# Short attention: the combination of the two score maps divided between VectorE and GpSimd

## The chip, the cores and the metric

The kernel runs on one core of a Trainium2 chip. The metric is the time of one execution on the device in microseconds; a run of several executions gives a median. The profile shows one further execution, recorded by the hardware profiler: its engines are TensorE (PE, with its weight loads as PEld), VectorE (DVE), ScalarE (ACT), GpSimd (POOL) and the DMA queues, of which SyncE (SP) issues most.

## What is computed

Two sequences, of 512 and of 2048 tokens, pass through one hybrid layer: a recurrent mixer, a differential attention mixer, an output product and a gate. The change lies in the differential attention:

```python
def attend(args):
    qb, q0 = args                      # a block of 128 queries
    s = jnp.einsum('bqhmd,bkhmd->bhmqk', qb, k, preferred_element_type=f32)   # m: two maps
    ...
    s = s - slopes[None, :, None, None, None] * dist
    pr = jax.nn.softmax(s, axis=-1)
    att = pr[:, :, 0] - lam * pr[:, :, 1]
    return jnp.einsum('bhqk,bkhe->bqhe', att.astype(v.dtype), v)
```

There are 4 heads with two maps each. Every query block of every head takes two softmaxes over all keys, subtracts the second map from the first with a factor, and multiplies the result with the values.

## The kernel before

The program is a row of phases with a barrier between them. `attention_phase` runs twice: first as `at0` for the short sequence (512 tokens, `count` = 4 query blocks, `S` = 512), then as `at1` for the long one (2048 tokens, 16 blocks). The change touches the short one; the text calls it the short attention, and the other the long attention.

The work is cut into steps: step g is one query block and one head, blocks outermost, so the short attention has 16 steps, 0 to 15 (`LAST` = 16), and steps 8 to 15 belong to its last two query blocks. Each engine runs its own list of instructions in program order and waits for semaphores. In the short attention a step is made of these pieces:

- PE `scores(g)`: two products of 128 queries with 512 keys (map 0 and map 1, on the lower and upper 64 rows) into the PSUM tiles `at_g`.
- DVE `reduce(g)` (L2030): for each map, adds the distance term of `at_wide` to the scores and writes them to SBUF, with the row's extreme beside them: map 0 to `sc0[g % 4]` (`at_sca`, four buffers), map 1 to `sc1[g % 2]` (`at_scb`, two buffers).
- ACT `exp(g, m)` (L1968): the exponential of each map, with its row sums.
- DVE `combine(g)`: two small instructions (L2039, L2041) make the factor `cf`, then L2044 does `sc0 = sc1 * cf + sc0`. It counts the semaphore `att_done`.
- PE `turn(g)` (L2112): transposes the combined map; ACT copies it to `at_attT`.
- PE `values(g)` (L2126): the product with the values, in two halves.
- ACT `scaled(g)` (L1984), DVE `joined(g)` (L2050), POOL `summed(g)` (L1955): the two halves are scaled and added into the output tile `at_o`.

DVE's list is written out by hand. After `combine(0)` its pass g of the loop runs `reduce(g + 2)`, `combine(g + 1)`, `joined(g - 1)`. In passes 8 to 15 it also runs one piece of `following.distances` (L1707), an instruction with two inputs in SBUF which prepares the distance table of the long attention. PE's pass g is `turn(g)`, `values(g - 1)`, `scores(g + 3)`.

A constant `SHARED` says how many columns of a step DVE combines. In the long attention it is 1024 of 2048, and GpSimd does the rest in `combine_end` (L1946, L1948): one instruction multiplies the map 1 columns by `cf`, a second adds them to map 0. Each counts `att_pool`, so `att_pool` reaches 2g + 2 when step g is complete. In the short attention `SHARED` is `S`, so `combine_end` isn't called. The same test guards a wait of DVE at the start of `reduce`, since the buffer `sc1[g % 2]` was read by the combination two steps before:

```python
                if k == 0:
                    if g >= 2:
                        dve.wait_ge(s["att_done"], g - 1)
                        if SHARED < S:
                            dve.wait_ge(s["att_pool"], 2 * (g - 1))
```

Of the kernel before, what the change touches and what calls it, by code (L numbers as in the profile page):

```python
# [5 lines left out]
ALU = mybir.AluOpType  # L6
# [12 lines left out]
P = 128  # L19
# [1842 lines left out]
def attention_phase(nc, name, first, count, q_kT, o_tok, lam_d, ident, here, following, output):  # L1862


    S = count * P
# [4 lines left out]
    R = max(1, S // 1024)  # L1870
    BR = count // R
    t0 = first * P
    HD = DA_HEADS
    LAST = count * HD
    SHARED = 1024 if R == 2 else S
    with Phase(nc, name) as ph:
        kT, v, wide = here.kT, here.v, here.wide
        qz = [here.q0, ph.sb("qz1", [P, HD, P])]
        sc0 = [here.sc_room if output else ph.sb("sca0", [P, S])] + [ph.sb(f"sca{i}", [P, S]) for i in range(1, 4)]
        sc1 = [ph.sb(f"scb{i}", [P, S]) for i in range(2)]  # L1880
# [7 lines left out]
        cf = ph.sb("cf", [P, 2])  # L1888
# [6 lines left out]
        s = {n: ph.sem(n) for n in (  # L1895
            "const", "lam", "lam_exp", "q1", "sc_ready", "red", "exp_done", "half_evac", "att_step", "att_done", "att_pool",
            "tp_ready", "tp_evac", "pv_ready", "pv_evac", "o_done", "stored0", "stored1")}
# [7 lines left out]
        def scores_of(g, m):  # L1905
            return sc0[g % HD] if m == 0 else sc1[g % 2]

        def reduced(g, k, piece, m):
            return GP * g + 2 * (PIECES * k + piece) + m + 1
# [28 lines left out]
        def _(pool):  # L1938
# [3 lines left out]
            def combine_end(g):  # L1942
                i, h = g % 2, g % HD
                pool.wait_ge(s["att_step"], 2 * g + 2)
                pool.wait_ge(s["att_done"], g + 1)
                nc.gpsimd.tensor_scalar(sc1[i][:, SHARED:S], sc1[i][:, SHARED:S], cf[:, i:i + 1], 1.0, ALU.mult, ALU.mult).then_inc(s["att_pool"], 1)  # L1946
                pool.wait_ge(s["att_pool"], 2 * g + 1)
                nc.gpsimd.tensor_tensor(sc0[h][:, SHARED:S], sc0[h][:, SHARED:S], sc1[i][:, SHARED:S], ALU.add).then_inc(s["att_pool"], 1)  # L1948

# [7 lines left out]
            for g in range(LAST + 2):  # L1957
                if g < LAST and SHARED < S:
                    combine_end(g)
# [46 lines left out]
        @block.vector  # L2006
        def _(dve):
            first_steps = Steps(dve, output.s["first_step"], 0) if output else None

            def reduce(g, k):  # L2010
                n, h = g // HD, g % HD
                away = (count - 1 - n) * P
# [5 lines that stand above are left out]
                    if g == 0:  # L2018
                        dve.wait_ge(s["wide1"], 8)
                    if g >= HD:  # L2020
                        dve.wait_ge(s["tp_ready"], R * (g - HD + 1))
                for i in range(PIECES):
                    at, last = k * W + 512 * i, k == NG - 1 and i == PIECES - 1
                    for m in range(2):
                        dve.wait_ge(s["sc_ready"], reduced(g, k, i, m))
                        if k or i:
                            dve.wait_ge(s["red"], reduced(g, k, i, m) - 2)
                        elif g >= 2:
                            dve.wait_ge(s["exp_done"], 2 * (g - 2) + m + 1)
                        nc.vector.tensor_tensor_reduce(out=scores_of(g, m)[:, at:at + 512], in0=gb[m][:, 512 * i:512 * i + 512],  # L2030
                                                       in1=wide[:, away + at:away + at + 512], scale=-SLOPES[h],
                                                       scalar=mx[:, g % 2, m:m + 1] if k or i else 3e38, op0=ALU.add, op1=ALU.min,
                                                       accum_out=(nm if last else mx)[:, g % 2, m:m + 1]).then_inc(s["red"], 1)

            def combine(g, r):
                i, h = g % 2, g % HD
                if r == 0:
                    dve.wait_ge(s["exp_done"], 2 * g + 2)
                    nc.vector.reciprocal(ri[:, h, :], rs[:, i, :]).then_inc(s["att_step"], 1)  # L2039
                    dve.wait_ge(s["att_step"], 2 * g + 1)  # L2040
                    nc.vector.scalar_tensor_tensor(cf[:, i:i + 1], rs[:, i, 0:1], ri[:, h, 1:2], nlam[:, :], ALU.mult, ALU.mult).then_inc(s["att_step"], 1)  # L2041
                    dve.wait_ge(s["att_step"], 2 * g + 2)
                part = slice(BR * P * r, BR * P * r + BR * P)
                nc.vector.scalar_tensor_tensor(sc0[h][:, part], sc1[i][:, part], cf[:, i:i + 1], sc0[h][:, part], ALU.mult, ALU.add).then_inc(s["att_done"], 1)  # L2044

            def joined(g):
                dve.wait_ge(s["pv_ready"], g + 1)
                if g >= 2:
                    dve.wait_ge(s["o_done"], g - 1)
                nc.vector.tensor_scalar(o2[:, g % 2, :], pb[1][:, 0:P], ri[:, g % HD, 0:1], None, ALU.mult).then_inc(s["half_evac"], 1)  # L2050

            for g in range(2):
                for k in range(NG):
                    reduce(g, k)
            dve.wait_ge(s["const"], 16)
            nc.vector.tensor_tensor(lv[:, 0:4:2, :], lv[:, 0:4:2, :], lv[:, 1:4:2, :], ALU.mult).then_inc(s["lam"], 1)
            dve.wait_ge(s["lam"], 1)
            nc.vector.tensor_reduce(ls[:, 0:2], lv[:, 0:4:2, :], AX.X, ALU.add).then_inc(s["lam"], 1)
            dve.wait_ge(s["lam"], 2)
            dve.sem_inc(s["lam"], 1)  # L2060
            dve.wait_ge(s["lam_exp"], 1)
            nc.vector.tensor_tensor(nlam[:, :], ls[:, 3:4], ls[:, 2:3], ALU.subtract).then_inc(s["lam"], 1)
            dve.wait_ge(s["lam"], 4)
            nc.vector.tensor_scalar(nlam[:, :], nlam[:, :], -LAM_INIT, None, ALU.add).then_inc(s["lam"], 1)
            dve.wait_ge(s["lam"], 5)
            combine(0, 0)
            for g in range(LAST):
                n, h = g // HD, g % HD
                more, two = g + 1 < LAST, g + 2 < LAST
                if two:  # L2070
                    reduce(g + 2, 0)
                if more:
                    combine(g + 1, 0)
                if two and NG == 2:
                    reduce(g + 2, 1)
                if g:
                    joined(g - 1)
                if following and n >= count - 2:
                    following.distances(dve, (n - count + 2) * HD + h)
                if output and n >= count - 4:  # L2080
                    output.vector_part(dve, first_steps, (n - count + 4) * HD + h, s["tp_ready"], R * (HD * n + 1))
            joined(LAST - 1)

        @block.tensor
        def _(pe):
# [16 lines left out]
            def turn(g, r):  # L2102
                if r == 0:
                    pe.wait_ge(s["att_done"], g + 1)
                else:
                    pe.wait_ge(s["att_pool"], 2 * g + 2)
                if R * g + r:
                    pe.wait_ge(s["tp_evac"], 2 * (R * g + r))
                for c in range(BR):
                    at = (BR * r + c) * P  # L2110
                    for i, rows in enumerate((lower, upper)):
                        last = nc.tensor.transpose(tb[i][:, 64 * c:64 * c + 64], sc0[g % HD][rows, at:at + P], ident[rows, rows])  # L2112
                last.then_inc(s["tp_ready"], 1)
# [20 lines left out]
            for g in range(LAST):  # L2134
                n, h = g // HD, g % HD
                if output and n == count - 4 and h == 1:
                    pe.wait_ge(output.s["y_evac"], 2)
                turn(g, 0)
                if g:
                    values(g - 1, 0)  # L2140
                if g + 2 < LAST and NG == 2:
                    scores(g + 2, 1)
                if R == 2:
                    turn(g, 1)
                    if g:
                        values(g - 1, 1)
                if g + 3 < LAST:
                    scores(g + 3, 0)
                if output and n == count - 4 and h == 0:
                    pe.wait_ge(s["tp_evac"], 2 * R * (g + 1))  # L2150
                    output.turn(pe, tb, ident)
# [570 lines left out]
```

## Time and profile before

| | us |
|---|---|
| time, median of 3 (3165.26 to 3167.28) | 3166.6 |
| time of the profiled execution | 3164.75 |
| its span, first to last instruction | 3163.0 |
| PE busy in the span | 3054.4 (97%) |
| DVE busy | 2320.4 (73%) |
| ACT busy | 1467.9 (46%) |
| POOL busy | 827.7 (26%) |

The profiled execution took 1.75 us more than its span, and 1.85 us less than the median of the other runs. The busy shares are means over all phases and say little on a single one: the short attention lies between 1918.57 us (its first product) and 1974.30 us (its last POOL instruction), under 2% of the span, and has to be read by itself. In the rows below, a time in brackets is how long the engine sat idle before the instruction, and behind the arrow stands what it waited for. Instructions of one engine overlap a little in these records, so a step is best read from start to start.

### The profile page before, as it was taken

The numbers are of one execution on the slowest core, as the hardware profiler recorded it, in microseconds if no ns is written. First come the engines' busy times: TensorE is split into PE (matmuls) and PEld (weight loads), VectorE is DVE, ScalarE is ACT, GpSimd is POOL, SyncE is SP. The second block draws the span as 40 slices with busy tenths as digits, with TensorE's granted clock in tenths as the row PEclk, the third lists the DMA queues.
The fourth block names the chain that finished last, engine by engine and source line by source line (L and its number), as shares of the span: only waits on it lengthen the run. The fifth ranks groups of instructions, "written<-read, shape, count | busy, mean of one in ns | idle before, by whom it ended". The sixth has DMA issues, their size and how long they took to land. (4 is left out here: it accounts for less than half of the span.)

```text
span 3163.0 us, 67330 instructions
## 1 busy us (share of the span) xinstructions
PE 3054.4 (97%) x26625; PEld 2065.9 (65%) x26625; DVE 2320.4 (73%) x4206; ACT 1467.9 (46%) x3409; POOL 827.7 (26%) x1147
## 2 busy tenths in 40 slices
PE   7999999999999999899999988999999989999998
PEld 6888888544444444499999985677777744444444
DVE  4676675589999999277777767888888968854444
ACT  3555555444443544444444424677777722213322
POOL 0332333310000000133333311344444422222211
PEclk9999999999999999899999998999999999999999
DMA  4434443731414513565555557100000165521211
GB/s 170 160 113 161 153 134 126 268 137 55 131 53 120 155 48 90 146 194 182 154 153 154 158 165 233 57 15 22 15 19 19 68 245 176 175 92 60 90 60 44
DMA packets 312297, 377.45 MB, mean 119 GB/s; under 512 B 121756, under 2 KB 233832, under 8 KB 309552
## 3 DMA queue, kind: packets, MB, share of 16 engines
q1 hardware_dynamic: 295920, 361.38, 35.9%
q10 hardware_dynamic: 16064, 11.77, 1.2%
q8 instruction: 212, 3.47, 0.4%
q14 instruction: 101, 0.83, 0.1%
HBM read 205.31 MB, written 167.77 MB: 118 GB/s over the span
## 5 line engine op out<-in xcount | busy, mean ns | idle before, releaser
L2100 PE MATMUL at_g<-at_kT,at_qz 64*128 64x512 f32 x1088 | 285.7, 611 | 14.8 <-PEq L44 9.5
L2126 PE MATMUL at_pb<-at_v,at_attT 64*128 64x128 f32 x4352 | 282.6, 277 | 5.9 <-ACT at_o L1984 2.7
L658 PE MATMUL cv_pj<-u_room,w 128*128 128x257 f32 x1248 | 280.2, 384 | 2.0 <-DVEq L491 1.1
L658 PEld LDWEIGHTS cv_pj<-u_room,w 128*128 128x128 f32 x1248 | 237.2, 191 | 46.6 <-issue 12.0
L2126 PEld LDWEIGHTS at_pb<-at_v,at_attT 64*128 64x128 f32 x4352 | 261.3, 188 | 7.8 <-issue 7.6
L1083 PE MATMUL rs_tm<-w,rs_uT 128*128 128x512 f32 x480 | 207.7, 592 | 0.0
L1976 ACT COPY at_attT<-at_tb 128x512 f32<-128x512 f32 (+1 forms) x288 | 146.7, 561 | 109.2 <-PE at_tb L2112 109.2
L1023 DVE TENSOR_TENSOR rs_tmp<-rs_tt,u_room 128x63 f32<-128x63 f32 (+20 forms) x189 | 169.7, 898 | 27.0 <-POOL rs_tt L907 21.3
L1083 PE MATMUL rs_tm<-w,x_pair 128*128 128x512 f32 x416 | 183.0, 600 | 6.5 <-PEq L44 6.5
L658 PE MATMUL cv_pj<-cv_uT,w 128*128 128x257 f32 x832 | 183.5, 379 | 0.0
L1025 DVE TENSOR_TENSOR rs_tt<-rs_tt,rs_tmp 128x63 f32<-128x63 f32 (+20 forms) x189 | 173.3, 917 | 6.5
L658 PEld LDWEIGHTS cv_pj<-cv_uT,w 128*128 128x128 f32 x832 | 156.3, 189 | 26.9 <-issue 4.6
L2100 PEld LDWEIGHTS at_g<-at_kT,at_qz 64*128 64x128 f32 x1088 | 121.0, 192 | 78.0 <-issue 50.1
L1083 PEld LDWEIGHTS rs_tm<-w,rs_uT 128*128 128x128 f32 x480 | 90.4, 190 | 110.0 <-issue 110.0
L176 POOL TENSOR_TENSOR pack_room<-cv_ak,cv_up 128x512 f32<-128x512 f32 x38 | 52.2, 1375 | 399.5 <-ACT full L390 399.5
L2337 ACT COPY fn_ops<-fn_tr 128x512 f32<-128x512 f32 x60 | 35.0, 583 | 248.8 <-PE fn_tr L2547 246.7
L1968 ACT ACTIVATE at_sca<-at_sca,at_nm 128x2048 f32<-128x2048 f32 (+1 forms) x64 | 107.8, 1684 | 87.6 <-DVE at_nm L2030 87.6
L1083 PEld LDWEIGHTS rs_tm<-w,x_pair 128*128 128x128 f32 x416 | 79.4, 193 | 104.3 <-issue 104.3
L2604 PE MATMUL fn_acc<-pack_room,fn_ops 128*128 128x512 f32 x320 | 147.1, 593 | 0.4 <-DVE fn_xh L2474 0.4
L2604 PE MATMUL fn_acc<-at_kT,fn_ops 128*128 128x512 f32 x320 | 141.2, 593 | 2.1 <-issue 2.1
L2030 DVE CUSTOM_DVE_ANT_0 at_scb<-at_g,at_wide,at_mx 128x512 f32<-128x512 f32 x192 | 143.1, 745 | 0.0
L337 ACT COPY cv_win<-cv_pj 128x257 f32<-128x257 f32 x120 | 44.5, 371 | 210.7 <-PE cv_pj L658 210.5
(378 smaller groups left out, 7189.8 us busy)
## 6 DMA issues: line engine op xcount, KB each, us to landing
scratch_packs<-pack_room SPq DMA_DIRECT2D x19, 2048.0 KB, 6.7
pack_room<-scratch_packs SPq DMA_DIRECT2D x54, 640.0 KB, 4.4
un_pk<-scratch_packs SPq DMA_DIRECT2D x25, 640.0 KB, 4.3
w<-in_w_in_dram SPq DMA_DIRECT2D x6, 2048.0 KB, 14.3
scratch_gate<-rs_tok_out SPq DMA_DIRECT2D x40, 256.0 KB, 2.6
scratch_local<-un_local_out SPq DMA_DIRECT2D x80, 128.0 KB, 2.0
at_v<-scratch_gate SPq DMA_DIRECT2D x20, 512.0 KB, 6.2
fn_xh<-in_x_dram SPq DMA_DIRECT2D x10, 1024.0 KB, 5.0
```

The lines of the kernel that those rows point to most:

```text
L176: engine.tensor_tensor(pk_of(k)[:, :, at:at + P], v, e, ALU.mult).then_inc(s[signal], 1)
L337: nc.scalar.copy(dst[0:rows_of(i), HALF * hf:HALF * hf + HALF], pj[n % 3][at:at + rows_of(i), 0:HALF]).then_inc(s["pj_evac"], 1)
L658: last = nc.tensor.matmul(pj[n % 3][0:r, 0:HALF], w[:, c, m * P:m * P + r], uT[b % 2][:, c, HALF * hf:HALF * hf + HALF], start=(c == 0), s ...
L1023: st.step(nc.vector.tensor_tensor(part, column, row, ALU.mult))
L1025: last = nc.vector.tensor_tensor(target, target, part, ALU.add)
L1083: last = nc.tensor.matmul(tm[n % 6][:, :], uT[b % 2][:, k, half], w[:, k, at:at + 512], start=(k == 0), stop=(k == KC - 1))
L1968: nc.scalar.activation(t[:, 0:S], t[:, 0:S], ACT.Exp, bias=nm[:, g % 2, m:m + 1], scale=-1.0, accum_out=rs[:, g % 2, m:m + 1]).then_inc(s[ ...
L1976: nc.scalar.copy(attT[g % 2][:, BR * r:BR * r + BR, half], tb[i][:, 0:64 * BR].rearrange("p (c q) -> p c q", q=64)).then_inc(s["tp_evac"], 1)
L2030: nc.vector.tensor_tensor_reduce(out=scores_of(g, m)[:, at:at + 512], in0=gb[m][:, 512 * i:512 * i + 512], in1=wide[:, away + at:away + at ...
L2100: nc.tensor.matmul(gb[m][:, c * 512:(c + 1) * 512], qz[n % 2][rows, h, :], kT[rows, h, at:at + 512], start=True, stop=True).then_inc(s["sc ...
L2126: last = nc.tensor.matmul(pb[i][:, 0:P], attT[g % 2][rows, c, :], v[rows, c, h * P:(h + 1) * P], start=(c == 0), stop=(c == count - 1))
L2604: last = nc.tensor.matmul(banks(g)[bank][:, :], ops[g % 2][:, a, k, :], rhs[:, k, :], start=(fresh and k == 0), stop=(k == Q - 1), skip_gr ...
```

## The change

The short attention's `SHARED` becomes 256. DVE's combination then covers columns 0 to 255 of each step, and GpSimd's `combine_end` is called in the short attention too, for columns 256 to 511. PE's `turn` waits for `att_pool` in its last part, which in the short attention is its only part. The long attention's values of `SHARED`, and its instructions, stay what they were.

```diff
-    SHARED = 1024 if R == 2 else S
+    SHARED = 1024 if R == 2 else 256
...
-                part = slice(BR * P * r, BR * P * r + BR * P)
-                nc.vector.scalar_tensor_tensor(sc0[h][:, part], sc1[i][:, part], cf[:, i:i + 1], sc0[h][:, part], ALU.mult, ALU.add).then_inc(s["att_done"], 1)
+                part = slice(0, SHARED)
+                if SHARED:
+                    nc.vector.scalar_tensor_tensor(sc0[h][:, part], sc1[i][:, part], cf[:, i:i + 1], sc0[h][:, part], ALU.mult, ALU.add).then_inc(s["att_done"], 1)
...
                 if r == 0:
                     pe.wait_ge(s["att_done"], g + 1)
-                else:
+                if r == R - 1:
                     pe.wait_ge(s["att_pool"], 2 * g + 2)
```

Two conditions that the diff doesn't show turn true with it, since they ask whether `SHARED < S`: the call of `combine_end` on GpSimd, and DVE's wait at the start of `reduce` quoted above.

On DVE, at the combination of step 1 (the pattern is the same in all 16 steps): `at_scb` and `at_sca` are the two maps in SBUF, and the row with ISA is `reduce` of the step two further on.

```order
 L2039 RECIPROCAL at_ri<-at_rs 128x2
 L2041 SCALAR_TENSOR_TENSOR at_cf<-at_rs,at_ri,at_nlam 128x1
-L2044 SCALAR_TENSOR_TENSOR at_sca<-at_scb,at_cf,at_sca 128x512
+L2045 SCALAR_TENSOR_TENSOR at_sca<-at_scb,at_cf,at_sca 128x256
 L2030 ISA at_sca,at_nm<-at_g,at_wide 128x512
 L2030 ISA at_nm 128x1
```

DVE's order is the same, and one instruction per step is half as wide.

On POOL, from the start of the short attention; the IOTA fills the long attention's distance table, and L1955 is `summed`:

```order
 L1700 IOTA at_wide 128x3968
-L1955 TENSOR_TENSOR at_o<-at_o 128x128 x16
+L1946 TENSOR_SCALAR at_scb<-at_scb,at_cf 128x256
+L1948 TENSOR_TENSOR at_sca<-at_sca,at_scb 128x256
+L1946 TENSOR_SCALAR at_scb<-at_scb,at_cf 128x256
+L1948 TENSOR_TENSOR at_sca<-at_sca,at_scb 128x256
+L1946 TENSOR_SCALAR at_scb<-at_scb,at_cf 128x256
+L1948 TENSOR_TENSOR at_sca<-at_sca,at_scb 128x256
+L1955 TENSOR_TENSOR at_o<-at_o 128x128
```

POOL gets two more instructions per step, 32 in all, and `summed(g)` now stands behind `combine_end(g + 2)`.

## Rows read from the trace of the kernel before

**Rows 1.** Stretches: length; busy (count) of PE, PEld, DVE, ACT, POOL; clock; DMA; GB/s:

```profile
1932.00:1933.00 1.00, 1.00 (x12) 1.00 (x12) 0.90 (x2) 0.74 (x3) 0.00 (x0) 0.50 0.70 172
1934.00:1935.00 1.00, 1.00 (x21) 0.95 (x19) 0.55 (x1) 0.53 (x3) 0.16 (x1) 1.00 0.60 148
1935.00:1952.00 17.00, 16.82 (x181) 11.24 (x178) 16.45 (x55) 15.00 (x47) 2.74 (x6) 1.00 0.77 282
```

**Rows 2.** DVE in order of time: start us, us, instruction, idle before:

```profile
1949.27 0.75 DVE L2044 SCALAR_TENSOR_TENSOR at_sca<-at_scb,at_cf,at_sca 128x512 f32<-128x512 f32 x1
...
1950.20 0.68 DVE L2030 CUSTOM_DVE_ANT_0 at_sca<-at_g,at_wide 128x512 f32<-128x512 f32 x1
...
1951.87 0.75 DVE L2044 SCALAR_TENSOR_TENSOR at_sca<-at_scb,at_cf,at_sca 128x512 f32<-128x512 f32 x1
...
1952.80 0.67 DVE L1707 SCALAR_TENSOR_TENSOR at_wide<-at_wide 128x496 f32<-128x496 f32 x1
1953.39 0.68 DVE L2030 CUSTOM_DVE_ANT_0 at_sca<-at_g,at_wide 128x512 f32<-128x512 f32 x1
...
1955.06 0.75 DVE L2044 SCALAR_TENSOR_TENSOR at_sca<-at_scb,at_cf,at_sca 128x512 f32<-128x512 f32 x1
```

**Rows 3.** Start of the long attention, DVE and POOL, in order of time:

```profile
1993.07 1.28 DVE L2044 SCALAR_TENSOR_TENSOR pack_room<-at_scb,at_cf,pack_room 128x1024 f32<-128x1024 f32 x1
...
1994.54 1.13 POOL L1946 TENSOR_SCALAR at_scb<-at_scb,at_cf 128x1024 f32<-128x1024 f32 x1 [19.79 <-DVE pack_room L2044]
1995.75 2.35 POOL L1948 TENSOR_TENSOR pack_room<-pack_room,at_scb 128x1024 f32<-128x1024 f32 x1
...
1998.23 0.69 DVE L2030 CUSTOM_DVE_ANT_0 at_sca<-at_g,at_wide 128x512 f32<-128x512 f32 x1 [3.87 <-POOL pack_room L1948]
```

**Rows 4.** Groups of instructions on DVE by shape: count, busy us, mean ns:

```profile
L2044 DVE SCALAR_TENSOR_TENSOR at_sca<-at_scb,at_cf,at_sca 128x1024 f32<-128x1024 f32 x48 | 61.7, 1285 | 1.7
...
L2044 DVE SCALAR_TENSOR_TENSOR at_sca<-at_scb,at_cf,at_sca 128x512 f32<-128x512 f32 x16 | 12.0, 751 | 0.6
```

**Rows 5.** Groups of instructions on POOL by shape:

```profile
L1948 POOL TENSOR_TENSOR at_sca<-at_sca,at_scb 128x1024 f32<-128x1024 f32 x48 | 113.7, 2369 | 4.0
...
L1946 POOL TENSOR_SCALAR at_scb<-at_scb,at_cf 128x1024 f32<-128x1024 f32 x64 | 71.6, 1119 | 244.1 <-DVE at_sca L2044 171.7 <-DVE pack_room L2044 72.4
L1297 POOL TENSOR_SCALAR un_ad<-pack_room,at_v 128x128 f32<-128x128 f32 x108 | 64.9, 601 | 0.1
```

**Rows 6.** POOL in the short attention, in order of time:

```profile
1950.43 0.46 POOL L1955 TENSOR_TENSOR at_o<-at_o 128x128 f32<-128x128 f32 x1 [2.14 <-DVE at_o L2050]
1953.03 0.75 POOL L1955 TENSOR_TENSOR at_o<-at_o 128x128 f32<-128x128 f32 x1 [2.14 <-DVE at_o L2050]
```

**Rows 7.** Late long attention, DVE in order of time:

```profile
2462.76 1.22 DVE L1827 TENSOR_TENSOR at_kT<-at_kT,fn_st 128x1024 f32<-128x1024 f32 x1
...
2471.68 1.96 DVE L1829 TENSOR_TENSOR at_kT<-at_kT,fn_st 128x1024 f32<-128x1024 f32 x1
```

**Rows 8.** The same stretch, POOL in order of time:

```profile
2470.19 2.36 POOL L1948 TENSOR_TENSOR at_sca<-at_sca,at_scb 128x1024 f32<-128x1024 f32 x1
```

**Rows 9.** DVE in the first steps, in order of time:

```profile
1926.69 0.75 DVE L2044 SCALAR_TENSOR_TENSOR at_sca<-at_scb,at_cf,at_sca 128x512 f32<-128x512 f32 x1
...
1929.16 0.75 DVE L2044 SCALAR_TENSOR_TENSOR at_sca<-at_scb,at_cf,at_sca 128x512 f32<-128x512 f32 x1
...
1934.45 0.69 DVE L2030 CUSTOM_DVE_ANT_0 at_sca<-at_g,at_wide 128x512 f32<-128x512 f32 x1 [0.91 <-PE at_g L2100]
...
1936.13 0.75 DVE L2044 SCALAR_TENSOR_TENSOR at_sca<-at_scb,at_cf,at_sca 128x512 f32<-128x512 f32 x1
```

**Rows 10.** The last steps of the short attention, DVE and PE:

```profile
1967.78 0.75 DVE L2044 SCALAR_TENSOR_TENSOR at_sca<-at_scb,at_cf,at_sca 128x512 f32<-128x512 f32 x1
...
1969.74 0.75 DVE L2044 SCALAR_TENSOR_TENSOR at_sca<-at_scb,at_cf,at_sca 128x512 f32<-128x512 f32 x1
...
1970.55 0.46 PE L2112 MATMUL at_tb<-ident,at_sca 64*128 64x64 f32 x8 [0.45 <-DVE at_sca L2044]
```

## The prediction

> **What bounds the kernel now.** I looked first at how busy the engines are in the short attention alone [rows 1]. From 1935 to 1952 us DVE is busy 16.45 of 17.00 us and PE 16.82; POOL is busy 2.74. TensorE's granted clock is 1.00 there, its 2.4 GHz level; at 1932 us it was still 0.50, the 1.2 GHz level. So two engines look full, and the order of waits has to tell which of them sets the pace. The second view is DVE in order of time [rows 2]. From one combination (L2044) to the next is 1951.87 - 1949.27 = 2.60 us without a piece of `distances`, and 1955.06 - 1951.87 = 3.19 us with one. No row of these two steps has an idle time: DVE goes from instruction to instruction, so here DVE sets the pace, and PE follows it closely. In the first steps it is the other way round: at 1934.45 DVE had idled 0.91 us for PE's products [rows 9]. That is the place at the low clock.
>
> If the change only shortened DVE, it would give a little back in each step. I therefore looked for who will wait for GpSimd, and the long attention shows it, since it already works this way [rows 3]. DVE ends a combination at 1993.07 + 1.28 = 1994.35; POOL starts its first instruction at 1994.54, its second at 1995.75, ends at 1998.10; and DVE, which waits at the start of `reduce`, goes on at 1998.23. It had idled 3.87 us, put down to POOL. This is the wait on `att_pool` in `reduce`, which the change turns on in the short attention.
>
> **The change, part by part: DVE.** The instruction took 751 ns on 512 columns and 1285 ns on 1024 [rows 4], so 1.04 ns for a column. On 256 columns that makes 0.751 - 256 x 0.00104 = 0.48 us, 0.27 us less. Over 16 steps DVE is spared 4.3 us.
>
> **POOL, two instructions per step.** L1948 takes 2.37 us on 1024 columns [rows 5], and the same form of instruction 0.46 us on 128 [rows 6]: 2.13 ns for a column, so 0.46 + 128 x 0.00213 = 0.73 us on 256. L1946 takes 1.12 us on 1024 columns and has no second width in the trace. If all of it goes with the columns, 256 cost 0.28 us. The nearest other TENSOR_SCALAR is L1297, 0.60 us on 128 columns [rows 5]; a line from it to L1946 gives 0.67 us, but that is another form (one operation instead of two), so it is the upper bound. L1948's line has a fixed part of 0.46 - 128 x 0.00213 = 0.19 us; with that fixed part L1946 costs 0.19 + 0.25 x 0.93 = 0.42 us. I take 0.42, between the bounds. The hand-overs come from [rows 3]: DVE to POOL 0.19, first to second instruction 1995.75 - 1994.54 - 1.13 = 0.08, POOL to DVE 0.13. The whole detour is 0.19 + 0.42 + 0.08 + 0.73 + 0.13 = 1.55 us from the end of DVE's combination of step g until DVE may start `reduce(g + 2)`.
>
> **The new wait and what is queued behind it.** DVE's list after `combine(g)` is `joined(g - 2)`, then `reduce(g + 2)`. The reduction writes `sc1[g % 2]`, which `combine_end(g)` still reads, so it must wait for the very step whose combination has just ended. In the long attention the second half of the reduction lies between; with one piece of 512 keys nothing does. Behind the waiting instruction stand the reduction, and behind that the next combination, which POOL waits for. DVE and POOL thus take turns. Before, DVE reached the reduction 1950.20 - 1950.02 = 0.18 us after the combination's end [rows 2]; now it is 1.55 us. From the start of the reduction to the next combination's start is 1951.87 - 1950.20 = 1.67 us. The step becomes 0.48 + 1.55 + 1.67 = 3.70 us in place of 2.60. PE had at most 2.60 us of work in a step, so its products are ready when the reduction may start, and its own new wait costs nothing there.
>
> **Steps 3 to 9.** From the combination of step 3 at 1936.13 [rows 9] to that of step 9 at 1951.87 [rows 2] are six steps, 15.74 us. Six times 3.70 is 22.2: **+6.5 us**.
>
> **Steps 9 to 14, with `distances`.** From 1951.87 to 1967.78 [rows 10] are five steps, 15.91 us. The piece of 0.67 us [rows 2] fits in the wait: it starts 1952.80 - 1952.62 = 0.18 us after the combination's end. If it disturbed nobody, the step would still be 3.70, and the loss 5 x 3.70 - 15.91 = +2.6 us. But POOL's instruction beside such a piece took 0.75 us where it otherwise took 0.46 [rows 6], though they overlapped only from 1953.03 to 1952.80 + 0.67 = 1953.47: of 0.44 us it lost 0.29. And DVE loses too when POOL is first: L1829, started at 2471.68 in POOL's instruction that ended at 2470.19 + 2.36 = 2472.55, took 1.96 us, where its like takes 1.22 [rows 7, 8]. Whoever is second waits. The piece starts in the same tenth of a microsecond as POOL's first instruction, so the two queue up in one order or the other; I take 0.4 us more (of 0 to 0.67), a step of 4.10: **+4.6 us**.
> The Trainium skill (SBUF — State Buffer, "SBUF: two separate sides") says that a VectorE operation with two SBUF inputs and a GpSimd operation exclude each other for the whole instruction. By that rule all of the 0.67 us would count, and these five steps would come to 5 x 4.37 - 15.91 = +5.9 us, an estimate; the trace agrees in kind, with 0.29 of 0.44 us.
>
> **The first steps.** Step 0's combination starts at 1926.69 as before. With 3.70 us a step, that of step 3 would start at 1937.8, 1.7 us late. At the low clock PE is the slower one: from the end of step 1's combination at 1929.16 + 0.75 = 1929.91 to the reduction that waited for PE at 1934.45 [rows 9] were 4.54 us. Starting from POOL's end in step 1 (1930.39 + 0.48 + 1.42 = 1932.29) gives 1936.8, and the combination of step 3 at 1938.5, 2.4 us late. I take **+2.0**.
>
> **The end.** From step 14 to 15 there is no reduction, so the step of 1969.74 - 1967.78 = 1.96 us [rows 10] loses DVE's 0.27 and may lose as much to the piece of `distances`: **0**, between -0.3 and +0.5. After the last combination nothing covers POOL: PE's transposition started 1970.55 - 1969.74 = 0.81 us after it [rows 10]; now 0.48 + 0.19 + 0.42 + 0.08 + 0.73 + 0.06 = 1.96, and some 0.4 more beside `distances`: **+1.5**. The end of the phase is a barrier, so everything behind it moves by the sum.
>
> **Sum.** 2.0 + 6.5 + 4.6 + 0 + 1.5 = **+14.6 us**. On the profiled execution's 3164.75 us that is 3179.4; the median shown is 1.85 us higher, so I predict 3181 us. Low end: L1946 at 0.28 saves 0.14 in some 13 turns (-1.8), no collision (-2.4), the smaller ends of start and finish (-0.9): +9.5. High end: L1946 at 0.67 (+3.3), the whole collision (+1.6), the larger ends (+0.9): +20.4. As times, 3176 and 3187.
>
> **Rivals.**
> *DVE's gain stands.* If the new wait of DVE doesn't bind, DVE keeps its 4.3 us and only the end costs 1.5: -2.8 us, 3164. That is the case only if POOL's part is over when DVE comes to the reduction anyway, 0.18 us after the combination, or 0.18 + 0.59 with `distances` (1953.39 - 1952.80). The hand-overs alone make 0.40 us. For it speaks nothing but a possible misreading of the list. Chance 0.04. Even then the change is within 0.2%, 6.3 us, about what a measurement of this kernel can tell from none.
> *The wait binds only in part*, say since both of POOL's instructions are far shorter on 256 columns than their lines say: half of the detour would leave about +3 us, 3170. Chance 0.05.
> *TensorE's clock stays low.* PE now idles about a microsecond in each step. It went from 0.50 to 1.00 between 1932 and 1935 us, where PE was busy throughout [rows 1]. If the pauses keep it at 1.2 GHz, or bring it back there, a step costs PE about the 4.54 us of above instead of 3.70: twelve steps make +10, together some +25 us, 3192. Against it: each pause is shorter than PE's work between two of them. Chance 0.08.
> *My forecast*, the detour on DVE's path at the full clock: 0.83.
>
> **How the numbers follow.** The forecast's own range is 3176 to 3187. I widen it to 3175 and 3189, which leaves out the two cases below 3171 and most of the clock's case. Slower by over 0.2% are the forecast and the clock's case, 0.91; within 0.2% the other two, 0.09, of which I leave 0.01 to faster by more, for what I haven't seen.
>
> **What would show it.** In the changed kernel's trace DVE's reductions of steps 2 to 15 should have an idle time before them that is put down to POOL, of 1.2 us or so without `distances` and somewhat less with it; L2045 about 0.48 us, L1946 0.42, L1948 0.73, the last longer beside `distances`; combinations 3.7 us apart in steps 3 to 9 and 4.1 in steps 9 to 14; the long attention the same as before, only later. I am wrong if DVE's idle times name PE, if the reductions follow the combinations at 0.2 us, or if the clock of 1940 to 1980 us is below 1.00.

## The result, and the profile after

The changed kernel took 3185.12 us (median of 6 runs, 3181.11 to 3187.85), the kernel before 3166.94 us (6 runs): a ratio of 1.0057, with a 95% interval of 1.0047 to 1.0067. It is slower by 18.2 us; 3181 were forecast, in a range of 3175 to 3189. The profiled execution took 3185.41 us.

The page of the changed kernel gives its span and busy time by engine:

```profile
span 3183.6 us, 67381 instructions
PE 3054.8 (96%) x26625; PEld 2066.3 (65%) x26625; DVE 2317.7 (73%) x4206; ACT 1469.0 (46%) x3409; POOL 849.3 (27%) x1179
```

DVE lost 2.7 us of work and POOL gained 21.6, yet the span grew by 20.6: the engine that set the pace has less to do, so the loss should be waiting. Nearly all of it lies in one place. From the first score product of the short attention to the first of the long one were 59.93 us before (1918.57 to 1978.50) and 78.09 us now (1919.05 to 1997.14), 18.16 more. Below, that stretch is called the stage. From the long attention's first product to its last `summed` are 558.54 us, as before (558.46); the other 2.4 us of the span lie elsewhere and are less than the spread of the runs.

DVE of the changed kernel in order of time, two plain steps and the start of the first one with a distance piece:

```profile
1942.20 0.48 DVE L2045 SCALAR_TENSOR_TENSOR at_sca<-at_scb,at_cf,at_sca 128x256 f32<-128x256 f32 x1
1942.60 0.34 DVE L2051 TENSOR_SCALAR at_o<-at_pb,at_ri 128x128 f32<-128x128 f32 x1
1944.27 0.69 DVE L2030 CUSTOM_DVE_ANT_0 at_sca<-at_g,at_wide 128x512 f32<-128x512 f32 x1 [1.33 <-POOL at_sca L1948]
...
1945.95 0.48 DVE L2045 SCALAR_TENSOR_TENSOR at_sca<-at_scb,at_cf,at_sca 128x256 f32<-128x256 f32 x1
1946.35 0.34 DVE L2051 TENSOR_SCALAR at_o<-at_pb,at_ri 128x128 f32<-128x128 f32 x1
1948.02 0.69 DVE L2030 CUSTOM_DVE_ANT_0 at_sca<-at_g,at_wide 128x512 f32<-128x512 f32 x1 [1.33 <-POOL at_sca L1948]
...
1960.95 0.48 DVE L2045 SCALAR_TENSOR_TENSOR at_sca<-at_scb,at_cf,at_sca 128x256 f32<-128x256 f32 x1
1961.35 0.34 DVE L2051 TENSOR_SCALAR at_o<-at_pb,at_ri 128x128 f32<-128x128 f32 x1
1961.61 0.66 DVE L1707 SCALAR_TENSOR_TENSOR at_wide<-at_wide 128x496 f32<-128x496 f32 x1
1963.56 0.69 DVE L2030 CUSTOM_DVE_ANT_0 at_sca<-at_g,at_wide 128x512 f32<-128x512 f32 x1 [1.28 <-POOL at_sca L1948]
...
1965.24 0.48 DVE L2045 SCALAR_TENSOR_TENSOR at_sca<-at_scb,at_cf,at_sca 128x256 f32<-128x256 f32 x1
```

POOL of the changed kernel, from the same steps:

```profile
1946.61 0.48 POOL L1946 TENSOR_SCALAR at_scb<-at_scb,at_cf 128x256 f32<-128x256 f32 x1 [2.05 <-DVE at_sca L2045]
1947.17 0.72 POOL L1948 TENSOR_TENSOR at_sca<-at_sca,at_scb 128x256 f32<-128x256 f32 x1
...
1961.61 1.02 POOL L1946 TENSOR_SCALAR at_scb<-at_scb,at_cf 128x256 f32<-128x256 f32 x1 [2.04 <-DVE at_sca L2045]
1962.71 0.72 POOL L1948 TENSOR_TENSOR at_sca<-at_sca,at_scb 128x256 f32<-128x256 f32 x1
```

Where [rows 2] show no idle time, DVE now stands still 1.33 us in each step and the row names POOL. POOL in turn stood still 2.05 us for DVE's combination. The two rows fit together: DVE's combination ends at 1946.43, POOL works from 1946.61 to 1947.89, DVE goes on at 1948.02. The combinations are 3.75 us apart (2.60 before), and 4.29 with a piece of `distances` (3.19 before).

The view of waits over the stage adds these up; columns: total us, times, longest:

```profile
POOL at_scb L1946 <- DVE at_sca L2045: 31.7, 15, 2.5
...
DVE at_sca L2030 <- POOL at_sca L1948: 17.9, 14, 1.6
```

### The profile page after: what moved, and what is told of

Read it like the earlier page. It is cut to its first block and busy times, and to the rows that moved or that the text cites. A ratio compares the mean times of both kernels' runs of the same rounds, so it can differ in the third digit from the quotient of the medians.

```text
span 3183.6 us, 67381 instructions
## 1 busy us (share of the span) xinstructions
PE 3054.8 (96%) x26625; PEld 2066.3 (65%) x26625; DVE 2317.7 (73%) x4206; ACT 1469.0 (46%) x3409; POOL 849.3 (27%) x1179
## 5 line engine op out<-in xcount | busy, mean ns | idle before, releaser
L1946 POOL TENSOR_SCALAR at_scb<-at_scb,at_cf 128x1024 f32<-128x1024 f32 (+1 forms) x80 | 82.2, 1027 | 276.3 <-DVE at_sca L2045 203.2
```

## The experiments

The theory: DVE and POOL take turns, since nothing of the next step lies between DVE's combination and the reduction that waits for POOL. The rivals: the loss is mostly the two engines disturbing each other on SBUF; or it is TensorE's clock, which the pauses of PE bring down. The kernels e1 to e11 were timed in 5 rounds beside the kernel before. The table gives the ratio with its interval and, from one profile each, the stage and its parts: "start" runs from the first product to step 3's combination, "a step" is the mean from combination to combination (6 steps, then 5), "end" runs from step 15's combination to the long attention's first product. The step from 14 to 15 has no column. Each kernel was profiled once, so the small parts of a stage show one execution only. All times in us.

| kernel | ratio | stage | start | a step, 3 to 9 | a step, 9 to 14 | end |
|---|---|---|---|---|---|---|
| before | 1 | 59.93 | 17.56 | 2.62 | 3.18 | 8.76 |
| the change | 1.0057 [1.0047, 1.0067] | 78.09 | 19.40 | 3.75 | 4.27 | 13.13 |
| e1 three buffers | 1.0033 [1.0021, 1.0046] | 68.96 | 17.54 | 3.12 | 3.44 | 12.97 |
| e2 480 columns | 1.0039 [1.0026, 1.0052] | 72.02 | 19.16 | 3.33 | 3.86 | 11.66 |
| e3 wait at map 1 | 1.0028 [1.0018, 1.0038] | 68.90 | 18.80 | 3.10 | 3.56 | 11.20 |
| e4 filler products | 1.0055 [1.0041, 1.0068] | 75.64 | 19.56 | 3.75 | 4.28 | 10.46 |
| e5 thin distances | 1.0044 [1.0031, 1.0058] | 74.53 | 20.07 | 3.75 | 3.78 | 11.06 |
| e6 three buffers, one exponential first | 1.0030 [1.0020, 1.0041] | 70.89 | 18.55 | 3.12 | 3.68 | 12.41 |
| e7 before, distances on POOL | 1.0002 [0.9993, 1.0010] | 61.23 | 17.86 | 2.86 | 2.89 | 10.27 |
| e8 three buffers, scores first | 1.0091 [1.0077, 1.0105] | 87.22 | 18.77 | 4.18 | 6.02 | 11.53 |
| e9 as e8, both exponentials first | 1.0097 [1.0084, 1.0111] | 88.70 | 19.42 | 4.03 | 6.04 | 13.18 |
| e10 three buffers, turn a step late | 1.0007 [0.9998, 1.0016] | 59.66 | 16.18 | 2.67 | 2.95 | 11.00 |
| e11 before, turn a step late | 1.0009 [1.0000, 1.0018] | 64.06 | 16.75 | 2.71 | 3.18 | 13.20 |

**e2: an eighth of the columns.** POOL gets 32 columns in place of 256.

```diff
-    SHARED = 1024 if R == 2 else 256
+    SHARED = 1024 if R == 2 else 480
```

> The change with 480 columns on VectorE and only 32 on GpSimd. Theory 1 (the taking of turns, most of it hand-overs and start costs): GpSimd's two instructions take about 0.29 and 0.26 us on 32 columns, a step is 0.72 + 0.17 + 0.29 + 0.08 + 0.26 + 0.15 + 1.67 = 3.3 us, with distances 3.9, the kernel 11 to 12 us slower than before, ratio 1.0036. Theory 2 (GpSimd's work on the columns costs, in proportion to them): an eighth of the loss, some 2 us, steps of 2.7, ratio 1.0007.

Measured: 3.33 us a step, 1.0039. POOL in this kernel:

```profile
1944.85 0.29 POOL L1946 TENSOR_SCALAR at_scb<-at_scb,at_cf 128x32 f32<-128x32 f32 x1 [2.28 <-DVE at_sca L2045]
1945.22 0.25 POOL L1948 TENSOR_TENSOR at_sca<-at_sca,at_scb 128x32 f32<-128x32 f32 x1
```

The detour is 0.17 + 0.29 + 0.08 + 0.25 + 0.14 = 0.93 us against some 1.59 with 256 columns. That is 0.66 less; DVE's own part on 480 columns takes 0.24 more (0.72 in place of 0.48), which leaves the 0.42 that the step lost. So an eighth of the work keeps 12.1 of the 18.2 us: what costs is that POOL stands in DVE's path at all, with its hand-overs and the fixed part of its instructions.

**e3: the wait half a reduction later.** The scores of map 0 go to `sc0`, which has four places; only map 1's buffer, with two, has to wait for POOL.

```diff
-                        if SHARED < S:
+                        if SHARED < S and R == 2:
                             dve.wait_ge(s["att_pool"], 2 * (g - 1))
...
                     for m in range(2):
+                        if R == 1 and m == 1 and g >= 2:
+                            dve.wait_ge(s["att_pool"], 2 * (g - 1))
```

> The change with VectorE's wait for GpSimd moved from the start of the reduction to between its two maps; only map 1's buffer has two places, map 0 has four. Theory 1: the reduction of map 0 (0.61 us) goes under GpSimd's part in 13 or 14 steps; a step falls from 3.75 to 3.14 us, with distances from 4.29 to 3.7, the kernel is 8 us faster than the changed one and 10 us slower than before, ratio 1.0032. Theory 2 (PE waits for GpSimd, and VectorE for PE): no change, ratio 1.0057.

Measured: 3.10 us a step, 3.56 with distances, 1.0028. Moving one wait by half a reduction (0.61 us) took 9.2 us off the stage, without one instruction less.

**e1: a third buffer for map 1**, so that the reduction waits for POOL's part of the step before.

```diff
-        sc1 = [ph.sb(f"scb{i}", [P, S]) for i in range(2)]
+        sc1 = [ph.sb(f"scb{i}", [P, S]) for i in range(3 if R == 1 else 2)]
+        N1 = len(sc1)
...
-                            dve.wait_ge(s["att_pool"], 2 * (g - 1))
+                            dve.wait_ge(s["att_pool"], 2 * (g - N1 + 1))
```

> The change with a third buffer for map 1 in the short attention, so that the reduction of step g + 2 waits for GpSimd's part of step g - 1, and not of step g; a wait guards the factor, which still has two places. PE's wait for GpSimd stays. Theory 1 (VectorE and GpSimd take turns because the reduction needs the buffer that GpSimd still reads): the idle times before the reductions that name GpSimd vanish, a step falls from 3.75 to about 2.8 us (PE's wait then sets it: combination, GpSimd, transposition, products, over two steps some 5.65 us), the steps with distances come to 3.05 to 3.3, and the kernel is about 5 us slower than before, from the start and the end, ratio 1.0017. Theory 2 (what costs is GpSimd's work itself, or PE's wait for it): nothing changes, steps of 3.7, ratio 1.0057. Theory 3 (TensorE's clock): the clock stays at 1.00 if the pauses go, and the time falls with it only by the 2 to 3 us of the end.

Measured: half of the loss gone, but 3.12 us a step, not 2.8, and 1.0033, not 1.0017. DVE's reductions now name others:

```profile
1941.97 0.69 DVE L2031 CUSTOM_DVE_ANT_0 at_sca<-at_g,at_wide 128x512 f32<-128x512 f32 x1 [0.71 <-PE at_g L2104]
...
1948.56 0.69 DVE L2031 CUSTOM_DVE_ANT_0 at_sca<-at_g,at_wide 128x512 f32<-128x512 f32 x1 [1.06 <-ACT at_scb L1969]
```

PE and ACT are late because their own lists put the transposition of step g, which waits for POOL, ahead of work for the next steps. Four runs asked which of these orders counts.

**e6: one exponential ahead of the copy of the transposition**, on ACT, besides the third buffer.

```diff
+                if R == 1 and g + 2 < LAST:
+                    exp(g + 2, 0)
                 for r in range(R):
                     turned(g, r)
-                if g + 2 < LAST:
+                if R == 2 and g + 2 < LAST:
                     exp(g + 2, 0)
```

> The change with three buffers for map 1, and with ScalarE's list in the short attention turned round: the exponential of map 0 of step g + 2 ahead of the two copies of step g's transposition, not behind them. With three buffers alone a step was 3.12 us, over two steps 6.24. Theory 5 (what is left is a chain through ScalarE: its copies wait for the transposition, that for GpSimd, and the exponentials queue behind the copies): a step falls to about 2.8 us, and the short attention from 69.0 to about 67 us, 7 us more than before the change. Theory 6 (what is left is PE's wait for GpSimd with the products and reductions behind it): steps stay at 3.1 us, time as with three buffers alone, ratio 1.0030.

Measured: 3.12 us a step and 1.0030, as in e1. ACT's order alone is not it. PE still stood still for POOL:

```profile
1944.64 0.46 PE L2118 MATMUL at_tb<-ident,at_sca 64*128 64x64 f32 x8 [1.24 <-POOL at_sca L1949]
```

**e8 and e9: the score products ahead of the transposition** on PE, and in e9 both exponentials ahead on ACT.

```diff
+                if R == 1 and g + 3 < LAST:
+                    scores(g + 3, 0)
                 turn(g, 0)
...
-                if g + 3 < LAST:
+                if R == 2 and g + 3 < LAST:
                     scores(g + 3, 0)
```

> The version with three map 1 buffers, and besides PE issues the score products of step g + 3 ahead of the transposition of step g in the short attention, so that they no longer stand behind PE's wait for GpSimd. Theory PE: with three buffers the remaining slowness (3.12 us a step in steps 3 to 9) is that wait of PE, which delays the scores and so DVE's reduction; then no reduction names PE or POOL any more, and a step falls to 2.8 us or less, where ScalarE's order (exponentials behind the copy of the transposition, which waits for GpSimd too) is the next wait. Theory ACT: ScalarE's order alone sets the step; then it stays at 3.0 to 3.2 us.

> As the run with the score products first, and besides ScalarE issues both exponentials of step g + 2 ahead of the copies of the transposition of step g in the short attention. Now no engine has anything of the next step behind a wait for GpSimd. If the alternation is all that the change cost, DVE alone sets the pace again and has 0.27 us less to do: 2.33 to 2.45 us a step in steps 3 to 9, in place of 2.60 before and 3.75 with the change, and 2.9 to 3.0 us with the distance pieces. With the longer start and end (+1.8 and about +2 to +4 us) the stage then takes about as long as before, 58 to 62 us, and the ratio to the kernel before is 0.9995 to 1.001. Rival: both engines collide on SBUF in each step, or another wait appears, and a step stays at 2.6 us or more; then the stage takes 64 us or more.

Both expectations failed. Most of steps 3 to 9 took 3.97 us in either kernel, and the steps with `distances` some 6 us, at a clock of 0.50 to 0.84 from 1960 to 1990 us in e8. In e8 no reduction names POOL, but DVE's `joined` does name PE:

```profile
1945.13 0.48 DVE L2048 SCALAR_TENSOR_TENSOR at_sca<-at_scb,at_cf,at_sca 128x256 f32<-128x256 f32 x1
1947.17 0.35 DVE L2054 TENSOR_SCALAR at_o<-at_pb,at_ri 128x128 f32<-128x128 f32 x1 [1.55 <-PE at_pb L2130]
1947.44 0.68 DVE L2031 CUSTOM_DVE_ANT_0 at_sca<-at_g,at_wide 128x512 f32<-128x512 f32 x1
```

I had overlooked that the score tiles exist once: `scores(g + 3)` must wait for `reduce(g + 2)`. With the scores in front, `values(g - 1)` stood behind that wait, DVE's `joined(g - 1)` behind the values, and the next reduction behind `joined`: a ring of DVE and PE in place of that of DVE and POOL.

**e10: everything behind POOL one step later.** Three buffers, and in every engine's list `turn`, `values`, `turned`, `scaled`, `joined` and `summed` move one step down.

```diff
+    late = 1 if R == 1 else 0
...
-                turn(g, 0)
-                if g:
-                    values(g - 1, 0)
+                if g >= late:
+                    turn(g - late, 0)
+                if g > late:
+                    values(g - 1 - late, 0)
```

> Three map 1 buffers, and in the short attention the transposition, the value product and all that follows them (ScalarE's copy and scaling, VectorE's scaled half, GpSimd's sum) stand one step later in every engine's list. PE and ScalarE then wait for GpSimd's part a whole step after it was issued. The two runs before showed why this is needed: with the scores alone moved ahead, the value product waited behind them for VectorE's reduction, and VectorE's own list waited for the value product. Theory: the loss is the alternation, and with nothing of the next step behind a wait for GpSimd, DVE sets the pace and has 0.27 us less to do: 2.33 to 2.5 us a step in steps 3 to 9 (before 2.60, the change 3.75), 2.9 to 3.3 with the distance pieces, no reduction waits for POOL; the last transposition and value products come after the last step, 1.5 to 3 us more at the end, so that the whole is within 3 us of before: ratio 0.999 to 1.001. Rival: DVE and GpSimd hold each other up on SBUF in each step, or a wait that I haven't seen takes over: 2.6 us or more a step, ratio over 1.001.

Measured: what is left of the loss can't be told from nothing, 1.0007 [0.9998, 1.0016], with the same 256 columns on POOL. DVE of e10, a step without a piece of `distances`, and the start of one with it:

```profile
1945.63 0.48 DVE L2056 SCALAR_TENSOR_TENSOR at_sca<-at_scb,at_cf,at_sca 128x256 f32<-128x256 f32 x1
1946.04 0.34 DVE L2062 TENSOR_SCALAR at_o<-at_pb,at_ri 128x128 f32<-128x128 f32 x1
1946.42 0.69 DVE L2036 CUSTOM_DVE_ANT_0 at_sca<-at_g,at_wide 128x512 f32<-128x512 f32 x1
...
1948.09 0.48 DVE L2056 SCALAR_TENSOR_TENSOR at_sca<-at_scb,at_cf,at_sca 128x256 f32<-128x256 f32 x1
...
1948.76 0.67 DVE L1707 SCALAR_TENSOR_TENSOR at_wide<-at_wide 128x496 f32<-128x496 f32 x1
```

and the first reduction after step 3's combination, then the busy time of the engines in the stretch of [rows 1], in the same columns:

```profile
1934.18 0.69 DVE L2036 CUSTOM_DVE_ANT_0 at_sca<-at_g,at_wide 128x512 f32<-128x512 f32 x1 [0.88 <-PE at_g L2114]
```

```profile
1935.00:1952.00 17.00, 16.94 (x186) 13.67 (x183) 16.36 (x56) 15.76 (x48) 10.57 (x19) 1.00 0.56 207
```

The step shown is 2.46 us, under the 2.60 of before, and no idle time of DVE names POOL. Five of the steps 3 to 9 took 2.41 to 2.53; the mean in the table is 2.67, which missed the expected 2.33 to 2.5, since the first of them took 3.77 us. There the clock was still 0.64 (1932 to 1934 us) and DVE idled for PE. A plain step thus gains some 0.14 and not the 0.27 that DVE is spared. PE, busy 16.94 of 17.00 us there, may be the next bound, but it was busy 16.82 before, and no run separates the two. What is won in the start and the steps goes at the end, 11.00 us against 8.76. And the stage isn't all: in this profile the long attention, from its first product to its last `summed`, took 561.04 us where it took 558.46 before.

**e11: the same later place in the kernel before**, to price it alone.

> The kernel before (VectorE combines all 512 columns) with the same later place of the transposition and of what follows it. It prices that move by itself: steps of 2.60 us as before, since DVE goes from instruction to instruction there, and 1 to 2 us more at the end; ratio 1.0000 to 1.0008. What the run with the division gains or loses against this one is the division's own doing.

Measured: 1.0009, just outside what was expected, and not to be told from e10. Its one profile shows a longer stage, 64.06 us, with an end of 13.20 and a clock of 0.59 from 1970 to 1975; over the 11 runs of each the two are the same. So, given an order that hides POOL, the division is worth nothing that can be measured here, and neither version beats the kernel before.

**e5: thin distance pieces**, for the rival of disturbance: each piece of `distances` covers 1 column in place of 496. The kernel leaves most of the distance tables unprepared, so it serves for times only.

```diff
-        columns = self.wide[:, part * width:(part + 1) * width]
+        columns = self.wide[:, part * width:part * width + 1]
```

> The change with each of the pieces that prepare the long attention's distance table cut to one column in place of 496 (on both tables; the distances of the attention are thereby wrong in most columns). The instructions stay, their work doesn't. Theory 1 with the collision (a VectorE instruction with two inputs in SBUF and a GpSimd instruction keep each other out): GpSimd's first instruction in the last eight steps takes 0.48 and not 1.02 us, the steps 9 to 14 fall from 4.29 to 3.75 to 3.8 us like those before them, the short attention from 78.2 to about 75 us. Theory 4 (the last eight steps are slow for another reason, the transfers that run beside them or their place): they stay at 4.2 to 4.3 us.

Measured: 3.78 us a step in steps 9 to 14, nearly the 3.75 of the others. POOL in this kernel, beside a thin piece:

```profile
1962.83 0.51 POOL L1946 TENSOR_SCALAR at_scb<-at_scb,at_cf 128x256 f32<-128x256 f32 x1 [2.05 <-DVE at_sca L2045]
```

It took 1.02 beside a full piece. So the disturbance by `distances` is real and costs 21.35 - 18.90 = 2.45 us in these steps, but it is a small part of the loss. Steps 3 to 9 have no such piece and lose 1.13 us each all the same, and in e10, where POOL works beside DVE's other instructions, DVE's combinations keep their 0.48 us in these steps.

**e4: filler products**, for the rival of the clock: spare products into a PSUM bank that nobody reads keep PE busy from step 4 on.

```diff
+                if R == 1 and g >= 4:
+                    for c in range({13: 10, 14: 1, 15: 2}.get(g, 4)):
+                        nc.tensor.matmul(spare[0][:, 0:P], ident[:, :], ident[:, :], start=True, stop=True)
```

> The change with products of the identity with itself into a PSUM bank that nobody reads, on PE behind the products of each step from step 4 on (4 of them, 10 after step 13, 1 after 14, 2 after 15), where PE waits for GpSimd anyway. They add work and change no result. Theory 1 alone: time as with the change, ratio 1.0057, steps of 3.75 as before. Theory 3 (a part of the loss at the end of the phase is TensorE at 1.2 GHz, since it idles): the granted clock stays 1.00 to the end of the short attention, the values of the last two steps take 1.16 and not 2.07 us, the end loses about 2 us less, ratio 1.0050.

Measured: the ratio, 1.0055, can't be told from that of the change, but the stage can be read. The changed kernel first, then e4, both in the view of stretches with the columns of [rows 1]:

```profile
1965.00:1970.00 5.00, 3.23 (x32) 1.93 (x30) 3.61 (x12) 3.03 (x11) 2.16 (x3) 1.00 1.05 277
1970.00:1975.00 5.00, 3.23 (x30) 1.92 (x28) 3.65 (x12) 3.00 (x9) 2.68 (x4) 0.82 0.69 174
1975.00:1980.00 5.00, 4.18 (x30) 2.66 (x28) 3.17 (x10) 2.42 (x7) 2.78 (x5) 0.50 0.02 5
```

```profile
1970.00:1975.00 5.00, 4.32 (x42) 3.13 (x41) 3.65 (x12) 3.01 (x9) 2.68 (x4) 1.00 0.66 167
1975.00:1980.00 5.00, 4.32 (x43) 3.21 (x41) 3.08 (x10) 2.31 (x7) 2.78 (x5) 1.00 0.00 2
```

The clock stays at its upper level with the fillers, and the steps are the same, 3.75 and 4.28 us. Only the end is shorter, 10.46 us against 13.13. The execution hardly gained by it: the long attention, from its first product to its last `summed`, took 560.73 us in e4's profile against 558.54 in the changed kernel's. Of these 2.2 us 1.65 come at one place, where the clock fell once more (it was 1.00 at that step in the kernel before):

```profile
2420.00:2424.00 4.00, 4.00 (x50) 4.00 (x50) 0.60 (x1) 1.07 (x2) 3.15 (x2) 0.57 0.00 0
```

The profiles of e2, e3, e5 and e10 have a longer long attention too, 560.4 to 561.0 us; those of the other kernels have 558.4 to 559.0. Why these five kernels have it isn't shown.

**e7: the other way to use POOL's free time.** In the kernel before, POOL prepares the distance table in 16 pieces of 248 columns, behind each combination, and DVE's pieces go.

```diff
+        self.nc.gpsimd.tensor_scalar(tmp[:, 0:width], columns, 0.0, -2.0, ALU.max, ALU.mult).then_inc(self.s["wide1"], 1)
+        pool.wait_ge(self.s["wide1"], 2 * part + 1)
+        self.nc.gpsimd.tensor_tensor(columns, columns, tmp[:, 0:width], ALU.add).then_inc(self.s["wide1"], 1)
```

> The kernel before the change, with another piece of VectorE's work given to GpSimd: the preparation of the long attention's distance table, in 16 pieces of 248 columns of two instructions each, one behind each step's combination. Nobody in the short attention waits for it. Theory 1 (work for GpSimd costs where VectorE waits for it in the same step, and is free where nobody does): no wait for GpSimd before a reduction, the steps 9 to 14 fall from 3.18 to 2.6 us, the short attention from 59.9 to about 56 us, the kernel 3 to 4 us faster than before, ratio 0.9989. Theory 2 (GpSimd's work itself slows VectorE, by keeping it out of SBUF): steps of more than 2.8 us all through, no gain or a loss.

Measured: 1.0002, no gain. The forecast of my theory, 0.9989 and 2.6 us a step, failed, and that of its rival came. No reduction waits for POOL, and the steps of 3.18 fall to 2.89, but those of 2.62 rise to 2.86. DVE and POOL in this kernel:

```profile
1944.08 0.35 DVE L2055 SCALAR_TENSOR_TENSOR at_cf<-at_rs,at_ri,at_nlam 128x1 f32<-128x1 f32 x1
1944.46 0.91 DVE L2058 SCALAR_TENSOR_TENSOR at_sca<-at_scb,at_cf,at_sca 128x512 f32<-128x512 f32 x1
```

```profile
1942.58 1.04 POOL L1715 TENSOR_SCALAR at_tmp<-at_wide 128x248 f32<-128x248 f32 x1 [0.64 <-DVE at_sca L2058]
1943.70 0.71 POOL L1717 TENSOR_TENSOR at_wide<-at_wide,at_tmp 128x248 f32<-128x248 f32 x1
1944.37 0.46 POOL L1966 TENSOR_TENSOR at_o<-at_o 128x128 f32<-128x128 f32 x1
```

DVE's two took 0.22 and 0.75 us in the kernel before; here they start inside POOL's additions. So POOL's work costs DVE something here even where nobody waits for it.

## Why the prediction was right, and where its sum was off

The mechanism held. The reductions of steps 2 to 15 name POOL, with 17.9 us in 14 waits, and e3 and e10 show that it is the order of waits and not the work: with POOL's work unchanged, e3 gave back half of the loss and e10 all of it. Term by term, in us:

| term | predicted | measured | 
|---|---|---|
| start, to step 3 | +2.0 | 19.40 - 17.56 = +1.84 |
| steps 3 to 9 | +6.5 (3.70 a step) | 22.50 - 15.74 = +6.76 (3.75) |
| steps 9 to 14 | +4.6 (4.10) | 21.35 - 15.91 = +5.44 (4.27) |
| step 14 to 15 | 0 | 1.71 - 1.96 = -0.25 |
| end | +1.5 | 13.13 - 8.76 = +4.37 |
| sum | +14.6 | +18.16 |

- **POOL's instructions.** L1948 took 0.72 us (0.73 predicted). L1946 took 0.48 where 0.42 was taken: its fixed part, from 0.29 us on 32 columns and 0.48 on 256, is 0.26 us and not L1948's 0.19. That is the 0.05 a step in steps 3 to 9.
- **The disturbance by `distances`.** I took 0.4 of 0 to 0.67 us; it was 1.02 - 0.48 = 0.54, and it fell on L1946, not on L1948 as my signs had it. POOL's L1946 started in the same hundredth as DVE's piece, 1961.61; the piece kept its 0.66 us, and POOL's row grew by those 0.54. The Trainium skill (SBUF — State Buffer, "SBUF: two separate sides") has the two exclude each other for the whole instruction. By that rule my estimate for these steps was 5.9 us; the trace's 5.44 is nearer to it than to my 4.6. My "whoever is second waits" doesn't hold by the starts in the records: in step 15 it was DVE's combination that was held up, though it started 0.05 us before POOL's addition:

```profile
1984.01 1.05 DVE L2045 SCALAR_TENSOR_TENSOR at_sca<-at_scb,at_cf,at_sca 128x256 f32<-128x256 f32 x1
1984.06 0.72 POOL L1948 TENSOR_TENSOR at_sca<-at_sca,at_scb 128x256 f32<-128x256 f32 x1
```

- **The end** is the mis-sized term: +1.5 predicted, +4.37 measured. PE of the changed kernel there, POOL's last sum, and the clock in the view of stretches:

```profile
1984.88 0.46 PE L2113 MATMUL at_tb<-ident,at_sca 64*128 64x64 f32 x8 [2.92 <-POOL at_sca L1948]
1985.15 1.14 PE L2127 MATMUL at_pb<-at_v,at_attT 64*128 64x128 f32 x16
1986.74 0.66 PE L2113 MATMUL at_tb<-ident,at_sca 64*128 64x64 f32 x8 [0.45 <-POOL at_sca L1948]
1987.15 2.07 PE L2127 MATMUL at_pb<-at_v,at_attT 64*128 64x128 f32 x16
1989.75 2.08 PE L2127 MATMUL at_pb<-at_v,at_attT 64*128 64x128 f32 x16 [0.54 <-ACT at_o L1984]
```

```profile
1992.36 0.45 POOL L1955 TENSOR_TENSOR at_o<-at_o 128x128 f32<-128x128 f32 x1 [1.86 <-ACT at_o L1984]
```

```profile
1985.00:1990.00 5.00, 4.01 (x50) 3.58 (x51) 1.74 (x5) 2.03 (x6) 2.56 (x5) 0.68 0.29 76
1990.00:1995.00 5.00, 1.83 (x16) 1.53 (x16) 0.53 (x2) 0.37 (x1) 0.95 (x2) 0.50 0.16 55
```

The last value product of the kernel before, and the last two of e4:

```profile
1972.60 1.16 PE L2126 MATMUL at_pb<-at_v,at_attT 64*128 64x128 f32 x16 [0.53 <-ACT at_o L1984]
```

```profile
1987.10 1.14 PE L2128 MATMUL at_pb<-at_v,at_attT 64*128 64x128 f32 x16
1988.81 1.16 PE L2128 MATMUL at_pb<-at_v,at_attT 64*128 64x128 f32 x16
```

The end has three parts. The last transposition starts 1986.74 - 1984.01 = 2.73 us after the last combination; 2.36 were predicted (1.96 + 0.4), 0.81 was before [rows 10]. That is POOL's detour, +1.92: the last combination, held up, took 0.57 more where I had 0.4, and POOL took over 0.30 us after its end, not 0.19. From there to the end of POOL's last sum are 1992.81 - 1986.74 = 6.07 us, 4.20 before: +1.87. The last two value products take 2.07 and 2.08 us where they took 1.16, as the clock had fallen; with e4's fillers this part is 4.13 us, and the detour stays 2.73. The prediction had no term for that. The last +0.58 lies between POOL's last sum and the long attention's first product, 4.33 us against 3.75. This part took 3.59 to 4.35 us in the 13 profiles and 3.75 in e11, whose last products took 2.08 us too, so it doesn't follow their clock; its cause stays open. Nor is it shown that the clock falls at the end in every execution: in e3, without fillers, the last products took 1.16 us.
- **The range** held in part by luck. It allowed 0.9 us for the larger start and end together, and the end alone was 2.87 over its term. What covered it were 3.3 us kept for an L1946 of 0.67 us, which took 0.48.
- **The rival of the clock** was half right. The sign that I named against myself did appear, a clock under 1.00 before 1980 us, but late, and not with the price of +10 us: e4's steps are the same at the full clock, since DVE and POOL set the pace. In this stage what it costs falls at the end, where DVE and POOL wait for PE's last products: some 1.9 us, in one profile.
- **"Its own new wait costs nothing"** (PE's, on POOL) holds for the change as made. It is the next bound as soon as DVE's wait is eased, as e1 and e6 showed. e10, which gave back the whole loss, had moved that wait as well.

Open: e10's end, 2.2 us longer than before, might be shortened by undoing the later place in the last two steps; that wasn't tried, and 2 us are within what the measurement can't tell from nothing.

## What to carry to other kernels

Before an engine off the path is given a part of a chain, look for what lies in the first engine's list between handing over and needing the result: here it was 0.18 us, and the helper needed 1.59. The amount handed over matters little then (an eighth of it kept two thirds of the loss); a buffer more and the order of every list that waits for the helper matter more. Even so nothing was won here by handing work over: e10 came out level with e11, and in e7, where nobody waited, the helper's work slowed DVE's by about as much as it spared. And when one product is put ahead of another, the second inherits the first one's wait, as e8 shows, and so does everything that waits for it.

## What the runs showed of the hardware that I had not expected

- POOL's TENSOR_SCALAR has no single price per column: multiply and multiply took 0.48 us on 256 columns (L1946), maximum and multiply 1.04 us on 248 (e7).
- The disturbance on SBUF goes both ways: DVE's combination of 256 columns took 1.05 us instead of 0.48 in step 15, where POOL's addition started 0.05 us after it (rows above). The reductions, which read one input from PSUM, took 0.68 or 0.69 us in every row shown here, whatever POOL did (in e10, 1946.42, beside a POOL instruction that started at 1946.29).
- TensorE's clock fell in the changed kernel while PE was busy 3.23 of 5.00 us, from 1970 us on, though the same 3.23 from 1965 to 1970 had gone with a clock of 1.00; with e4's 4.32 it stayed up to 1980 us. It was back at 1.00 from 1980 to 1985 in the changed kernel, where PE was busy only 1.89 us, so these rows give no rule.
